# A two-layer decoder trunk: half-unit first products, an early first gain, and a rearranged router

**Profile.** One profiled execution on the slowest core, in us unless ns is written; L12 is line 12 of the kernel. 1 busy time (PEld: TensorE's weight loads), 2 busy tenths in 40 slices (PEclk: granted clock), 3 DMA queues, 4 the chain that ended last, 5 costly groups with the idle time before them and its releaser, 6 DMA issues.

```text
span 1714.3 us, 20815 instructions
## 1 busy us (share of the span) xinstructions
PE 1656.7 (97%) x7850; PEld 1369.1 (80%) x7850; DVE 1309.2 (76%) x1343; ACT 1087.1 (63%) x1033; POOL 123.2 (7%) x181
## 2 busy tenths in 40 slices
PE   7999999999999999899999999999999999999996
PEld 5877877888787787688888888888888888888885
DVE  6566645454656765698898898998888988988986
ACT  5357555344435655577777777777777777777774
POOL 0000000000000000011111111111111111111110
PEclk9999999999999999899999999999999999999998
DMA  9632535555553242389999999999899999999993
GB/s 299 230 120 75 172 105 175 188 195 173 195 195 125 97 149 86 123 319 376 373 357 375 340 353 373 364 357 369 326 365 367 357 368 368 332 365 375 360 370 136
DMA packets 150685, 460.60 MB, mean 269 GB/s; under 512 B 10496, under 2 KB 13248, under 8 KB 150592
## 3 DMA queue, kind: packets, MB, share of 16 engines
q1 hardware_dynamic: 104688, 283.67, 46.1%
q0 software_dynamic: 45328, 174.60, 27.7%
q10 hardware_dynamic: 576, 1.05, 0.2%
HBM read 458.24 MB, written 1.05 MB: 268 GB/s over the span
## 4 chain that ended last, share of the span: by engine, by line
PE 89%; DVE 5%; ACT 2%; issue 2%; SPq 1%; DMA 0%; DVEq 0%; ACTq 0%
PE ps L1324 27%; PE ps L1326 27%; PE ps L1325 27%; DVE w_lo L753 2%; PE ps L1703 1%; PE ps L1354 1%; PE ps L1568 1%; ACT w_hi L443 1%; PE ps L1546 1%; PE ps L1459 1%; PE ps L1654 1%; PE ps L1655 0%; DMA kv<-mem 0%; PE ps L1664 0%; PE ps L1665 0%
## 5 line engine op out<-in xcount | busy, mean ns | idle before, releaser
L753 DVE TENSOR_TENSOR w_lo<-raw,w_hi 128x2048 fp32r<-128x2048 f32 x433 | 987.0, 2289 | 225.9 <-ACT w_hi L443 224.5
L443 ACT ACTIVATE w_hi<-raw 128x2048 fp32r<-128x2048 f32 x433 | 830.8, 1920 | 402.8 <-PE ps L1326 398.1
L1324 PE MATMUL ps<-w_hi,x_hi 128*128 128x512 f32 (+1 forms) x1152 | 450.7, 391 | 3.9 <-DVE w_lo L753 3.2
L1326 PE MATMUL ps<-w_hi,x_lo 128*128 128x512 f32 (+1 forms) x1152 | 446.6, 388 | 0.0
L1325 PE MATMUL ps<-w_lo,x_hi 128*128 128x512 f32 (+1 forms) x1152 | 446.4, 387 | 0.0
L1324 PE MATMUL ps<-w_hi,xe_hi 128*128 128x512 f32 x896 | 352.9, 394 | 4.8 <-DVE w_lo L753 2.7
L1326 PE MATMUL ps<-w_hi,xe_lo 128*128 128x512 f32 x896 | 349.1, 390 | 0.0
L1325 PE MATMUL ps<-w_lo,xe_hi 128*128 128x512 f32 x896 | 348.9, 389 | 0.0
L1324 PEld LDWEIGHTS ps<-w_hi,x_hi 128*128 128x128 f32 x1152 | 217.4, 189 | 51.1 <-DVE w_lo L753 4.5
L1326 PEld LDWEIGHTS ps<-w_hi,x_lo 128*128 128x128 f32 x1152 | 217.2, 189 | 44.5
L1325 PEld LDWEIGHTS ps<-w_lo,x_hi 128*128 128x128 f32 x1152 | 217.4, 189 | 42.6
(11 more groups left out here) (243 smaller groups left out, 1022.5 us busy)
## 6 DMA issues: line engine op xcount, KB each, us to landing
raw<-w_e SPq DMA_DIRECT2D x171, 1024.0 KB, 7.4
raw<-w_e POOLq DMA_DIRECT2D x165, 1024.0 KB, 7.7
raw<-w_ff SPq DMA_DIRECT2D x33, 1024.0 KB, 5.0
raw<-w_in SPq DMA_DIRECT2D x24, 1024.0 KB, 5.5
raw<-w_mkv SPq DMA_DIRECT2D x16, 1024.0 KB, 5.1
raw<-w_out SPq DMA_DIRECT2D x8, 1024.0 KB, 4.9
raw<-w_mq SPq DMA_DIRECT2D x8, 1024.0 KB, 5.0
raw<-w_mo SPq DMA_DIRECT2D x8, 1024.0 KB, 5.3
```

The source lines that it names most:

```text
L443: act.activation(w_hi[:, n % SPLIT, :], raw[:, n % RAW, :], ACT.Copy).then_inc(hi_split, 1)
L753: dve.tensor_tensor(w_lo[:, n % SPLIT, :], raw[:, n % RAW, :], w_hi[:, n % SPLIT, :].bitcast(F32), ALU.subtract).then_inc(lo_split, 1)
L1324: pe.matmul(o, xh, wh, start=first, stop=False, **kw)
L1326: return pe.matmul(o, xl, wh, start=False, stop=last, **kw)
```

**Old kernel.**

- time, median of 3 runs: 1719.42 us
- the profiled execution: 1716.14 us, span 1714.3 us
- TensorE matmul busy: 1656.7 us (97%)
- VectorE busy: 1309.2 us (76%)
- ScalarE busy: 1087.1 us (63%)
- splitting a unit, ScalarE (L443) / VectorE (L753), mean of one: 1920 ns / 2289 ns
- chain that ended last: PE 89%, DVE 5%, ACT 2%, issue 2%
- HBM read over the span: 458.24 MB, mean 268 GB/s

**Reference program.**

```python
for l in range(DEPTH):                       # DEPTH = 2, SEQ = 256, D_MODEL = 1024
    h = h + hybrid_mixer(rmsnorm(h, norm_mix_g[l]), cos, sin, w_in[l], ...)   # 12 heads
    h = h + memory_cross_attention(rmsnorm(h, norm_mem_g[l]), rmsnorm(mem, mem_norm_g[l]),
                                   w_mq[l], w_mkv[l], w_mo[l])
    hn = rmsnorm(h, norm_ffn_g[l])
    h = h + (dense_swiglu(hn, ...) if l == 0 else moe_swiglu(hn, ...))
return rmsnorm(h, final_norm_g)

def rmsnorm(x, g, eps=1e-6):
    return x * lax.rsqrt(jnp.mean(x * x, axis=-1, keepdims=True) + eps) * g

def moe_swiglu(h, w_router, w1, w3, w2):
    logits = h @ w_router                                  # 256 x 8
    top_vals, top_idx = lax.top_k(logits, 2)
    gates = jax.nn.softmax(top_vals, axis=-1)
    combine = jnp.sum(jax.nn.one_hot(top_idx, 8) * gates[..., None], axis=1)
    for e in range(8):
        y = y + combine[:, e:e + 1] * ((silu(h @ w1[e]) * (h @ w3[e])) @ w2[e])
    return y
```

**Patch.** At the start, x is loaded in two halves of columns and the first two weight units in two halves each, x's first half ahead of everything; the gain vectors are loaded by ScalarE's queue, and the first of them (the mixer's) has its own semaphore, transpose and copy, the other three are turned in the middle of the first unit. The first two units are split and waited for by halves. The angles, the lambda products, the memory's norm and the small weights' split move from ahead of the first unit's splits to places between later splits. TensorE is given transposes of the identity (`keep_warm`) that nobody reads, 10 ahead of the gain and 12 ahead of the first product.

At the router, half of its product (tiles 0 to 3) is moved into the last projection, the rows are copied by ScalarE ahead of the root instead of behind it, the table of the Sqrt is loaded between two groups of turned tiles, the split of the experts' third unit is moved behind the gathered rows (`ahead=2`), and 53 more `keep_warm` transposes stand between the steps. The moved bodies of `make_angles` are left out below.

```diff
+WARM = (10, 12)
+ROUTE_BANK = 1
...
                              t["w_router"][0].rearrange("(k p) n -> p k n", p=P)).then_inc(const_landed, 16)
-            gains = (t["norm_mix_g"], t["norm_mem_g"], t["mem_norm_g"], t["norm_ffn_g"])
-            for i, g in enumerate(gains):
-                sp.dma_start(gain_rows[16 * i:16 * i + 16, :],
-                             g.rearrange("l (k p) -> (l k) p", p=P)).then_inc(gains_landed, 16)
-            sp.dma_start(h[:, :, :], t["x"][0].rearrange("(t p) n -> p t n", p=P)).then_inc(x_landed, 16)
+            x_cols = t["x"][0].rearrange("(t p) n -> p t n", p=P)
+            def load_halves(n):
+                for k, signal in ((0, half_landed[n]), (2, raw_landed[n])):
+                    sp.dma_start(slot4(raw, n, RAW)[:, k:k + 2, :], w_in[0][n, :, k:k + 2, 0:COLS]).then_inc(signal, 16)
+            sp.dma_start(h[:, :, 0:COLS], x_cols[:, :, 0:COLS]).then_inc(x_landed, 16)
+            load_halves(0)
+            sp.dma_start(h[:, :, COLS:D], x_cols[:, :, COLS:D]).then_inc(x_rest, 16)
+            load_halves(1)
             for l in range(LAYERS):
...
                 if l == 0:
-                    for c in range(6):
+                    for c in range(1, 6):
                         for u in range(2):
                             load(n0 + 2 * c + u, w_in[l][u, :, :, c * COLS:(c + 1) * COLS])
-                            if (c, u) == (0, 1):
+                            if (c, u) == (2, 1):
                                 small_loads()
-                            if (c, u) == (1, 0):
+                            if (c, u) == (1, 1):
                                 sp.dma_start(kv[:, :, 0:D], t["mem"][0].rearrange("(t p) n -> p t n", p=P)).then_inc(mem_landed, 16)
...
                     split(n)
+            def split_half(n, part):
+                act.wait_ge((half_landed, raw_landed)[part][n], 16)
+                cols = slice(part * (UNIT // 2), (part + 1) * (UNIT // 2))
+                act.activation(w_hi[:, n, cols], raw[:, n, cols], ACT.Copy).then_inc((half_hi, hi_split)[part], 1)
             def turn_hi(tn, columns, groups=range(4)):
...
                 act.activation(rows[which], ps[0:8, bank, 0:SEQ], ACT.Copy).then_inc(rows_kept, 1)
-            def norm_stats(src, at, inc):
+            def norm_stats(src, at, inc, between=None):
                 for tt in range(TT):
                     link(act.activation(junk[:, :], src[:, tt, 0:D], ACT.Square, accum_out=stat[:, at, tt:tt + 1]))
+                if between is not None:
+                    between()
                 act.activation(stat[:, at, 4:6], stat[:, at, 0:2], ACT.Sqrt, scale=1.0 / D, bias=eps_c[:, 0:1]).then_inc(inc, 1)
-            def half_turns(tn, columns, b, more):
+            def half_turns(tn, columns, b, more, ends=False):
                 splits(b + 3, b + 5)
...
                 splits(b + 5, b + 6 + more)
+                if ends:
+                    act.activation(spare[:, :], eps_c[:, 0:1], ACT.Sqrt)
                 turn_hi(tn, columns, (2, 3))
-                splits(b + 6 + more, b + 7 + more)
+                if not ends:
+                    splits(b + 6 + more, b + 7 + more)
             for l in range(LAYERS):
...
                 if l == 0:
+                    for i, g in enumerate((t["norm_mix_g"], t["norm_mem_g"], t["mem_norm_g"], t["norm_ffn_g"])):
+                        act.dma_start(gain_rows[16 * i:16 * i + 16, :],
+                                      g.rearrange("l (k p) -> (l k) p", p=P)).then_inc(gains_landed if i else first_gain, 16)
+                    act.wait_ge(eps_made, 1)
+                    act.activation(spare[:, :], eps_c[:, 1:2], ACT.Copy)
+                    act.wait_ge(gains_kept, 1)
+                    turn_hi(0, lambda k: k, (0,))
+                    split_half(0, 0)
+                    turn_hi(0, lambda k: k, (1,))
+                    split_half(0, 1)
+                    split_half(1, 0)
+                    turn_hi(0, lambda k: k, (2, 3))
+                    split_half(1, 1)
+                    act.wait_ge(gains_kept, 2)
+                    splits(2, 4)
+                    norm_stats(h, 0, rs_est)
+                    splits(4, 9)
                     act.wait_ge(ang_ready, 1)
                     act.activation(cs[:, :, :, :], ang[:, 4, :, :, :], ACT.Sin).then_inc(sin_ready, 1)
-                    act.wait_ge(gains_kept, 1)
-                    turn_hi(0, lambda k: k, (0, 1))
-                    splits(0, 1)
-                    turn_hi(0, lambda k: k, (2, 3))
-                    splits(1, 2)
+                    act.wait_ge(mem_landed, 16)
+                    norm_stats(kv, N_MEM, mem_est)
+                    splits(9, 15)
+                    act.wait_ge(dots_ready, 1)
+                    act.activation(lam[:, 4:8], lam[:, 0:4], ACT.Exp).then_inc(lam_exp, 1)
                 else:
...
                     splits(n0 + 2, n0 + 3)
-                norm_stats(h, 3 * l, rs_est)
-                if l == 0:
-                    splits(2, 3)
-                    act.wait_ge(mem_landed, 16)
-                    norm_stats(kv, N_MEM, mem_est)
-                    act.wait_ge(dots_ready, 1)
-                    act.activation(lam[:, 4:8], lam[:, 0:4], ACT.Exp).then_inc(lam_exp, 1)
-                with act.Fori(0, 2) as i:
-                    for k in range(6):
-                        split(n0 + 3 + k, 6 * i, i)
+                    norm_stats(h, 3 * l, rs_est)
+                    with act.Fori(0, 2) as i:
+                        for k in range(6):
+                            split(n0 + 3 + k, 6 * i, i)
                 keep_rows(l, 7)
...
                 splits(n0 + 30, n0 + 31)
-                half_turns(6 * l + 5, lambda k: 48 + 8 * l + k, n0 + U_MO, 1 - l)
-                norm_stats(h, 3 * l + 2, rs_est)
+                half_turns(6 * l + 5, lambda k: 48 + 8 * l + k, n0 + U_MO, 1 - l, l == 1)
+                norm_stats(h, 3 * l + 2, rs_est, (lambda: keep_rows(2, 1)) if l else None)
                 if l == 0:
...
-            keep_rows(2, 1)
             act.wait_ge(ffn_rooted, 2)
...
             keep_xe(0, range(4))
-            expert(0, 0, 0, ahead=3)
+            expert(0, 0, 0, ahead=2)
             expert(0, 1, 0)
...
                     split(n)
+            def split_half(n, part):
+                dve.wait_ge((half_hi, hi_split)[part], n + 1)
+                cols = slice(part * (UNIT // 2), (part + 1) * (UNIT // 2))
+                dve.tensor_tensor(w_lo[:, n, cols], raw[:, n, cols], w_hi[:, n, cols].bitcast(F32),
+                                  ALU.subtract).then_inc((half_lo, lo_split)[part], 1)
             def turn_lo(tn, columns, tiles=range(KT)):
...
             dve.wait_ge(gains_turned, 1)
-            dve.tensor_copy(gain[:, 0:64], ps[:, 0, 0:64]).then_inc(gains_kept, 1)
+            dve.tensor_copy(gain[:, 0:16], ps[:, 0, 0:16]).then_inc(gains_kept, 1)
             dve.wait_ge(gains_kept, 1)
-            turn_lo(0, lambda k: k, range(4))
-            splits(0, 1)
+            turn_lo(0, lambda k: k, range(2))
+            split_half(0, 0)
+            turn_lo(0, lambda k: k, range(2, 4))
+            split_half(0, 1)
+            split_half(1, 0)
             turn_lo(0, lambda k: k, range(4, 8))
-            splits(1, 2)
-            norm(0)
+            dve.wait_ge(gains_turned, 2)
+            dve.tensor_copy(gain[:, 16:64], ps[:, 2, 16:64]).then_inc(gains_kept, 1)
+            split_half(1, 1)
             splits(2, 3)
-            dve.wait_ge(const_landed, 16 * 9)
...
                     splits(n0 + 2, n0 + 3)
-                if l == 0:
-                    dve.wait_ge(mem_est, 1)
-                    rstd(N_MEM)
-                else:
+                def norm_mem():
+                    dve.wait_ge((mem_landed, mem_again)[l], 16)
+                    for tt in range(TT):
+                        ins = dve.tensor_scalar(hn[:, tt, :], kv[:, tt, 0:D], root(N_MEM, tt), None, ALU.mult)
+                    ins.then_inc(source_ready, 1)
+                if l:
                     norm(3 * l)
-                dve.wait_ge((mem_landed, mem_again)[l], 16)
-                for tt in range(TT):
-                    ins = dve.tensor_scalar(hn[:, tt, :], kv[:, tt, 0:D], root(N_MEM, tt), None, ALU.mult)
-                ins.then_inc(source_ready, 1)
+                    norm_mem()
                 for c in range(6):
                     split(n0 + 3 + 2 * c)
+                    if l == 0 and c == 0:
+                        norm(0)
                     dve.wait_ge(unit_used, n0 + 2 * c + 2)
...
                     split(n0 + 4 + 2 * c)
+                    if l == 0 and c == 1:
+                        make_angles()
+                    if l == 0 and c == 3:
+                        dve.wait_ge(sin_ready, 1)
+                        dve.wait_ge(mem_est, 1)
+                        rstd(N_MEM)
+                        norm_mem()
+                    if l == 0 and c == 4:
```

(130 more changed lines are left out.)

**Forecast.** TensorE was taken to bound the kernel, its matmuls filling 97% of the span. Savings of 8 us at the start and 3.8 at the router, about 11.8 of 1719.4, gave 1707.6 us, range 1703 to 1713.

**Outcome.** New time over old: 0.9934, so faster.

The changed kernel takes 1706.9 us, median of four runs (1705.44 to 1709.28), against 1718.31 us for the four runs of the kernel before in the same comparison (1716.59 to 1719.49). The ratio is 0.9934, 95% interval 0.9918 to 0.995, so 8.6 to 14.1 us less.

What follows compares the result with a forecast made beforehand.

Steps and rivals of the forecast that it cites:

- The forecast for the start: Start of the kernel: all changes there together, with the turning of x's other half given back, save 8 us.
- first product 5.5 earlier: Start: TensorE's first product, at 14.90 us before, comes at an estimated 9 to 10 us, 5.5 us less.
- low clock avoided 2.5: Start: 15 cold products take 6 us, 0.40 each against 0.23 later; warm transposes remove most of these 2.5 us.
- a later stall of 1.4 gone: After the start: a stall of about 1.4 us, for a unit held up by angles and memory's norm, goes.
- 1.2 for the turning of x's other half: Start: turning x's other half now stands inside the first unit, which gives back 1.2 us.
- the root, the choice and the picks come 2.5 us earlier: Router: these three steps come some 2.5 us earlier; VectorE's own chain of about 4.5 us stays.
- the half product: Router: half of the product moves into a gap, one of three causes named for the 2.5 us.
- a split of 1.9 us: Router: a split of 1.9 us leaves ScalarE's way to the root, part of the 2.5 us.
- a table load of 1.28: Router: the table load of 1.28 us leaves ScalarE's way to the root, part of the 2.5 us.
- The term that was mis-sized: Router's gather: its 32 matmuls take 3.9 us at full clock instead of 5.8 at granted clock 0.50, 1.9 less.
- The third unit, split late: Experts: their third unit, split late, gives back about 0.6 us of the router's gain.
- The danger that was named: Clock stays low despite 75 transposes, which delay first products and counts; experts stall 3 us; about 1724 us; slower: chance 0.03.

**Why the prediction was right.**

The kernel got faster by 11.4 us between medians, where 11.8 was forecast, and the time of 1706.9 us is within 1 us of the forecast 1707.6. The main cause is the start: TensorE, which is busy for 97% of the span, makes its first product at 9.72 us instead of 14.90, and goes on at full clock, 0.23 us from product to product where it was 0.43, and with the start's part of the change alone the first expert product came 8.10 us earlier. All later places up to the router shift by the same amount: the distance between the two traces is 8.13 us behind the first projection and 8.16 at the last one.

The forecast for the start was 8 us, from four terms: first product 5.5 earlier (measured 5.2), low clock avoided 2.5 (without the 22 warm transposes there the kernel was 2.53 us late behind the first projection), a later stall of 1.4 gone (1.23 in the trace of before, none in the first 100 us after), less 1.2 for the turning of x's other half, now inside the first unit (1.17). The whole measured 8.1; the terms as measured add up to 7.8, and the rest is not assigned. Of the 5.2 us, 2.0 are the half units: with both first units waited for whole, the first product stood at 11.72 us. That kernel lost 5.46 us behind the projection, and not only these 2.0: another 1.7 because the second unit was ready only at 21.81 us, and 1.6 because the clock fell behind an idle time of 2.37 us, in spite of the transposes ahead of it. The forecast did not say that the halves and the transposes hang together in this way.

For the router the forecast was that the root, the choice and the picks come 2.5 us earlier; the gather came 2.4 us earlier relative to the projection ahead of it. The forecast laid this to the half product, a split of 1.9 us and a table load of 1.28 leaving ScalarE's way. The runs put most of it on the split, and on VectorE's part of it, which the forecast did not name: with the third unit's split put back ahead of the root on both engines, the choice was 2.16 us later, and all the other pieces together kept 0.30. In that kernel ScalarE had the square root ready at 697.9 us, but VectorE, behind its split of 2.29 us and the zeroing of its accumulator, came to the root only at 698.76. The table load is not without use for that: in the changed kernel VectorE waits 0.85 us for the square root, so with the load of 1.28 us still ahead of it the root would, by these rows, be later by about as much; this was argued, not run.

In the kernel before, the table load takes 1.28 us and the square root starts 1.30 us after the load began. The Trainium skill, "ScalarE: Activation LUTs", "What ACT_TABLE_LOAD costs", gives 1283 ns for the load and a drain of about 1380 ns with it. The first agrees with the trace; the drain does not show as a gap on either side of this load.

The term that was mis-sized is the gather, the product with the pick matrices. The forecast had it at full clock, 3.9 us instead of 5.8, so 1.9 less; it took 5.25, 0.56 less. Without any of the 53 warm transposes at the router it took 5.31, so they did not bring even this; what did is not shown. With 28 and 18 transposes in place of the 20 and 10 ahead of the counts and the gather it took 3.92 us in one trace, but it took 3.94 in another trace with 20 and 10, so the missing 1.3 us is the clock, and what decides it is not only how many transposes stand ahead. The third unit, split late, gave back 0.75 us where 0.6 was forecast. The router's net is 2.2 us, not 3.8, and the whole at the first addition of scattered rows is 10.35 us.

The medians' 11.4 agrees with that within their interval of 8.6 to 14.1. That it lies so near the forecast 11.8 is in part luck: the forecast had about 1.6 us too much at the router, and medians of four runs do not resolve this.

The danger that was named, that the clock stays low and the transposes stand in the way, came only at the gather, whose first 14 matmuls still ran at half clock, and there nothing was lost by it against before. The only work that they are seen to delay is the turning of h at the router, by 0.3 us against the kernel without them there. Nor did the experts swallow the gain; the 2.4 us lost there in one profiled execution are an idle at a loop's turn of 2.25 us instead of 1.40 and the half clock behind it.

**What to carry to other kernels.**

Where one engine is busy for nearly the whole span, look at its first product and at its few long waits, and count in each what comes between the data and the first useful instruction: here smaller first pieces and loads in the order of need were 5 us, more than any filler. Filler work for the clock was worth 2.5 us where it reached up to 0.23 us before the first product; where 2.37 us lay between, half clock came back behind the first products. An idle of 1.05 us behind filler ended at half clock in two traces and at full clock in one. So halve the piece that is waited for before filling the gap, and look in the trace whether the filler still reaches the work. A piece of later work that was put ahead of a critical chain to use idle time should be looked at on both engines that make it: here the split of the experts' third unit cost 2.2 us ahead of the choice and only 0.75 behind it.

**What the runs showed of the hardware.**

The same instructions with the same waits run at different clocks in different executions. The kernel with the split of the experts' third unit put back ahead of the root has the same program for TensorE as the changed kernel. In layer 1's attention both have the same idle times on TensorE to a few hundredths (0.86, 0.65 and 0.51 us between 586 and 593 us), yet one fell to half clock and one did not. The windows, first of the changed kernel, then of the other (length, busy us of PE, PEld, DVE, ACT and POOL, granted clock, DMA share, GB/s):

```profile
586.90:596.90 10.00, 8.80 (x57) 7.86 (x56) 4.24 (x25) 5.78 (x19) 0.00 (x0) 0.79 0.00 1
```

```profile
587.00:597.00 10.00, 8.56 (x67) 7.32 (x67) 5.47 (x28) 7.37 (x24) 0.00 (x0) 1.00 0.00 1
```

The granted clock 0.79 is the mean of stretches at 2.4 and at 1.2 GHz (0.50 from 594 to 598 us, 1.00 from 600 on). The fall costs 2.3 us: the first turned group of layer 1's last projection is at 682.92 us instead of 685.18. The kernel before has it too (0.80 from 595 to 605 us); the kernel without transposes at the router has it in layer 0's attention instead (0.85 and 0.81 from 150 to 170 us) and not in layer 1's, and so has the kernel that waits for its first two units as wholes (0.66 from 160 to 170 us). Of the eight traces seven show it in one of the two attention stages, and one in neither. Together with the turns of the expert loop, where TensorE stood between 0.22 and 2.25 us in the traces at the same place, this could explain times of one kernel that differ by 2 to 4 us; that it explains all of it was not tested.

The Trainium skill, "Runtime: NRT & Kernel Launch", "Instruction fetch mechanics", says that a taken branch whose target is outside the two fetched pages stalls the engine until it is fetched. The idle times at the loop's turns, named "issue" in the trace, would fit it; no run here tests it.
